# Scan and retention reworked, value centring in SBUF, and three reorderings in attention

**Trace summary.** How to read it: one execution, slowest core, us unless ns; L and a number is a source line. 1 busy time by engine, 2 the same in 40 slices (tenths; PEclk the granted TensorE clock), 3 DMA queues, 4 the chain that set the end, 5 groups by cost and what they waited for, 6 DMA issues and landing times.

```text
span 3919.3 us, 51980 instructions
## 1 busy us (share of the span) xinstructions
PE 3739.1 (95%) x22082; PEld 3010.0 (77%) x22082; DVE 2155.0 (55%) x3213; ACT 1487.3 (38%) x2555; POOL 100.2 (3%) x128
## 2 busy tenths in 40 slices
PE   8989899799999999999999999999999999999998
PEld 6688588686876777877777887888777778878886
DVE  6854645656443567467566445434565655454346
ACT  5733333135322344343355323223433553332233
POOL 0022000100000000000001000000000010000000
PEclk9999999899999999999999999999998999999999
DMA  3100123021331222323300233232232002322322
GB/s 141 60 3 4 60 87 106 13 97 65 102 113 49 78 89 81 103 87 106 96 1 17 65 97 102 92 100 89 90 108 71 1 17 90 101 98 89 104 88 79
DMA packets 90957, 297.52 MB, mean 76 GB/s; under 512 B 10084, under 2 KB 12644, under 8 KB 90213
## 3 DMA queue, kind: packets, MB, share of 16 engines
q1 hardware_dynamic: 88848, 286.50, 22.8%
q10 hardware_dynamic: 1876, 7.71, 0.5%
HBM read 292.07 MB, written 2.10 MB: 75 GB/s over the span
## 4 chain that ended last, share of the span: by engine, by line
PE 81%; DVE 12%; ACT 5%; issue 1%; POOL 0%; DMA 0%; SPq 0%; DVEq 0%; ACTq 0%
PE ps L639 21%; PE ps L641 20%; PE ps L640 20%; PE ps L1204 3%; DVE wlo L2077 2%; ACT whi L1359 2%; PE ps L1214 2%; PE psl L1223 2%; DVE ftm L2093 2%; PE ps L1223 1%; PE ps L778 1%; PE ps L662 1%; PE ps L664 1%; PE ps L663 1%; PE ps L783 1%
## 5 line engine op out<-in xcount | busy, mean ns | idle before, releaser
L2077 DVE TENSOR_TENSOR wlo<-wraw,whi 128x1024 fp32r<-128x1024 f32 (+5 forms) x603 | 664.1, 1103 | 1279.2 <-ACT whi L1359 1274.2
L1359 ACT ACTIVATE whi<-wraw 128x1024 fp32r<-128x1024 f32 (+5 forms) x603 | 577.9, 959 | 1279.7 <-PE ps L641 1196.2
L639 PE MATMUL ps<-HH,whi 128*128 128x512 f32 x1880 | 747.3, 398 | 10.7 <-DVE HL L2658 4.7
L640 PE MATMUL ps<-HL,whi 128*128 128x512 f32 x1880 | 735.2, 391 | 0.0
L641 PE MATMUL ps<-HH,wlo 128*128 128x512 f32 x1880 | 734.9, 391 | 0.0
L639 PEld LDWEIGHTS ps<-HH,whi 128*128 128x128 f32 x1880 | 354.8, 189 | 95.4 <-DVE HL L2658 8.1
L640 PEld LDWEIGHTS ps<-HL,whi 128*128 128x128 f32 x1880 | 355.0, 189 | 78.9 <-issue 5.8
L641 PEld LDWEIGHTS ps<-HH,wlo 128*128 128x128 f32 x1880 | 354.8, 189 | 74.8
L639 PE MATMUL ps<-HBh,whi 128*128 128x512 f32 x816 | 323.9, 397 | 8.8 <-DVE HBl L2658 6.3
L640 PE MATMUL ps<-HBl,whi 128*128 128x512 f32 x816 | 319.2, 391 | 0.0
L641 PE MATMUL ps<-HBh,wlo 128*128 128x512 f32 x816 | 319.2, 391 | 0.0
(11 more groups left out here) (648 smaller groups left out, 6172.1 us busy)
## 6 DMA issues: line engine op xcount, KB each, us to landing
wraw<-in_w_ff SPq DMA_DIRECT2D x88, 512.0 KB, 3.4
wraw<-in_w_bg SPq DMA_DIRECT2D x48, 512.0 KB, 3.5
wraw<-in_ffn_up SPq DMA_DIRECT2D x44, 512.0 KB, 3.2
wraw<-in_w_z SPq DMA_DIRECT2D x36, 512.0 KB, 3.2
wraw<-in_w_gate SPq DMA_DIRECT2D x32, 512.0 KB, 3.2
wraw<-in_w_br SPq DMA_DIRECT2D x32, 512.0 KB, 3.2
wraw<-in_w_rw SPq DMA_DIRECT2D x26, 512.0 KB, 3.3
wraw<-in_w_mam SPq DMA_DIRECT2D x24, 512.0 KB, 3.2
```

The source lines that it names most:

```text
L639: MM(b[0:m, :], hi[:, k, c0:c0 + m], x[0], start=(start and k == 0), stop=False)
L640: MM(b[0:m, :], hi[:, k, c0:c0 + m], x[1], start=False, stop=False)
L1359: ACTV(W.pair_of(n)[0], W.raw_of(n), ACT.Copy).then_inc(*up("act", "whi", n))
L2077: TT(l, W.raw_of(n), h.bitcast(F32), SUB).then_inc(*up("dve", "wlo", n))
```

**Starting point.**

| what | value |
|---|---|
| time, median of three runs (lowest to highest) | 3918.88 us (3918.01 to 3919.12) |
| time of the profiled execution | 3921.18 us |
| its span | 3919.3 us |
| busy share of TensorE, VectorE, ScalarE, GpSimd | 95%, 55%, 38%, 3% |
| scan, 694 to 790 us: TensorE busy, VectorE busy, granted clock | 72.31 us, 65.63 us, 0.82 |
| tail of retention, 1258 to 1287 us: TensorE busy, granted clock | 24.09 us, 0.88 |
| end of the first attention layer's projection, 1920 to 1972 us: TensorE busy, granted clock | 44.74 us, 0.82 |

**Reference program.**

```python
def mamba2_branch(...):                       # chunked scan, a_cum/decay per head
    decay = exp(where(causal, a_cum[l] - a_cum[s], -inf))
    y_diag = einsum('bclsgh,bcsghp->bclghp', (cm @ bm)[..., None] * decay, xs * dt)
    y_off  = einsum('bclgn,bcghpn,bclgh->bclghp', cm, prev_state, exp(a_cum))
    y = (y_diag + y_off + xs * d_skip) * silu(z)
    return rms_norm(y, norm_w)

def retention_branch(q, k, v, g, norm_w, cos, sin):   # 8 heads, qk dim 64, v dim 128
    y = (rotary(q) @ rotary(k).T * decay) @ v          # written in chunks, same sum
    yc = y - mean(y, axis=-1)                          # head_norm, over a head's 128 values
    y = yc * lax.rsqrt(mean(yc * yc, axis=-1) + EPS) * norm_w
    return silu(g) * y

def hybrid_layer(x, ...):                     # twice
    z = rmsnorm(x, mix_norm) @ w_in
    o_a = nsa_attention(...); o_b = swa_sink_attention(...)
    o_c = mla_attention(c_cq, c_ckv, c_kpe, ...)   # rmsnorm(cq), rmsnorm(ckv), one rotated k_pe
                                                   # joined to the keys of all 8 heads
    x = x + (g_a*(o_a @ w_a) + g_b*(o_b @ w_b) + g_c*(o_c @ w_c)) @ w_out
    ...
```

**Patch.** In the scan, the skip factors are multiplied in by ScalarE, the product with the decay comes one group later in VectorE's order, the two small transposes are made earlier, and TensorE no longer waits for all engines at the start. In retention, keys are not padded with zeros to 128 partitions: two heads of one tile are multiplied from its two halves of 64 partitions, in pairs. The values are centred per token and head in SBUF before they are used, so the mean of the output is not taken; the squares are summed between the scores, and the normalization runs between the projection tiles, with a float32r product of a high and a low part. In attention, the latents' norms are applied before the last quarter of the value projection has ended, the weight splits that follow it come after the values, PSUM banks of outputs are released one to two groups later, and ScalarE issues two DMAs for the rotated key part where GpSimd copied it.

```diff
-                for s in due("pe", *ends("mb")):
+                for s in due("pe", ("act", "xbc", 15)):
...
+                def scores(p, jb):
+                    n, banks = S - 128 * jb, [bank("rs", 2 * p + i, jb) for i in range(2)]
+                    for s in due("pe", ("dve", "rope", "rqk", 7)):
                         pe.wait_ge(*s)
-                    MM(by[:, 128 * jb:S], RV[:, jb, 128 * h:128 * h + 128], rpb[i % 4][:, 0:n], start=(jb == 0),
-                       stop=(jb == 3)).then_inc(*up("pe", "ry", i))
-                    if jb == 3:
-                        PS.let("ry", h)
-
-                for i in range(32 + 3):
-                    if i < 32:
-                        h, jb = i // 4, i % 4
-                        n = S - 128 * jb
-                        b = bank("rs", i)
-                        for s in due("pe", ("dve", "rope", "rqk", 7)):
+                    for i, lo, sl in halves:
+                        MM(banks[i][:, 0:n], RK[p][sl, 128 * jb:128 * jb + 128], RQ[p][sl, 128 * jb:S], start=True,
+                           stop=True).then_inc(*up("pe", "rs", 2 * p + i, jb))
...
+                def values(p, jb):
+                    n = S - 128 * jb
+                    for h in (2 * p, 2 * p + 1):
+                        by = bank("ry", h, hold=True) if jb == 0 else PS.slots[PS.at["ry", h]]
...
-                for h in range(8):
-                    b = bank("rm", h)
-                    for s in due("pe", *ends("rs")):
+                def y_norm(h):
+                    b = bank("rn", h)
+                    for s in due("pe", ("dve", "rvl")):
                         pe.wait_ge(*s)
-                    MM(b, C("ones"), Yt[h], start=True, stop=True).then_inc(*up("pe", "rm", h))
-                    if h:
-                        y_sum(h - 1)
-                y_sum(7)
-                for h in range(8):
-                    b = bank("rn", h)
-                    for s in due("pe", ("dve", "rvr")):
-                        pe.wait_ge(*s)
...
-                    MM(b, row(h), VRr, start=True, stop=True).then_inc(*up("pe", "rn", h))
+                    MM(b, RSEL[0:48, h:h + 1].to_broadcast([48, 128]), VR2[0:48, :], start=True,
+                       stop=True).then_inc(*up("pe", "rn", h))
+
+                steps = [(p, jb) for p in range(4) for jb in range(4)]
+                for t in range(16 + 2):
+                    if t < 16:
+                        scores(*steps[t])
+                    if t >= 2:
+                        values(*steps[t - 2])
+                    if t >= 8 and t % 4 == 0 and t < 17:
+                        y_sum(t // 2 - 4)
+                        y_sum(t // 2 - 3)
+                here("pe", "end", "rs")
+                for j in range(8):
+                    tile(("rg", j), "w_ret", (8 + j,), 8, H, hn)
+                    if j == 0:
+                        y_sum(6)
+                        y_sum(7)
+                    if j >= 2:
+                        y_norm(j - 2)
+                y_norm(6)
+                y_norm(7)
...
+                        for key in [k for k, n in over if n]:
+                            PS.let("ob", *key)
+                        over = [(k, 1) for k, n in over if not n]
...
-                        PS.let("ob", *x[0]["key"])
+                        over.append((x[0]["key"], 0))
...
+                    for need in due("act", ("pe", "xd", c, 1)):
+                        act.wait_ge(*need)
+                    for j in range(8):
+                        ins = ACTV(xs3[:, j, 128 * c:128 * c + 128], xs3[:, j, 128 * c:128 * c + 128], ACT.Copy,
+                                   scale=P("ssm_d", j))
+                    ins.then_inc(*up("act", "dx", c))
...
+                    ACTV(rtm[h % 4], PS.of("ry", h), ACT.Square).then_inc(*up("act", "rsq", h))
...
-                    hi(st + "t", "w", kg)
+                    if kg < 3:
+                        hi(st + "t", "w", kg)
                     next(steps, None)
+                    if kg == 2:
+                        ACTV(TDUM[0], ZERO, ACT.Sigmoid)
...
+                hi(st + "t", "w", 3)
+                ACTV(TDUM[1], ZERO, ACT.Exp)
...
+                x4, kpe = KALL.rearrange("p (j i n) -> p j i n", j=4, i=2), ZC[0]
+                for i, rs in enumerate((slice(64, 96), slice(0, 32))):
+                    load(x4[rs, :, i, :], "kpe%d" % i, bmid(kpe[rs, :], 4), l)
...
-                hi(st, "q", 0)
                 for j in range(4):
                     both((st, "k", j), KH, j, 1.0)
-                hi(st, "k")
...
+                    def decayed(g):
+                        for need in due("dve", ("act", "seg", c, g), ("dve", "cb", c)):
+                            dve.wait_ge(*need)
+                        TT(r3(MMt[g], 128), r3(MMt[g], 128), bmid(CB[:, 128 * g:128 * g + 128], 4),
+                           MUL).then_inc(*up("dve", "M", c, g))
...
-                        for need in due("dve", ("act", "seg", c, g)):
-                            dve.wait_ge(*need)
-                        TT(r3(M, 128), r3(M, 128), bmid(CB[:, 128 * g:128 * g + 128], 4), MUL).then_inc(*up("dve", "M", c, g))
+                        if g:
+                            decayed(g - 1)
+                    decayed(3)
...
+                def centre(g, c):
+                    m, v = RM[:, 16 * g + 4 * c:16 * g + 4 * c + 4], r3(RV[:, c, 512 * g:512 * g + 512], 128)
+                    for need in due("dve", ("act", "rv%d" % g, c)):
+                        dve.wait_ge(*need)
+                    RED(m, v, AXX, ALU.add).then_inc(*up("dve"))
+                    for need in due("dve", OWN):
+                        dve.wait_ge(*need)
+                    TS(m, m, -1.0 / 128, None, MUL).then_inc(*up("dve"))
+                    for need in due("dve", OWN):
+                        dve.wait_ge(*need)
+                    TT(v, v, bc(m, 128), ADD).then_inc(*up("dve", "rv%d" % g, c))
...
+                for kg in range(4):
+                    lo("rv0", "w", kg)
+                for kg in range(4):
+                    lo("rv1", "w", kg)
+                    centre(0, kg)
...
+                        if t in (2, 3, 6, 7):
+                            centre(1, (t - 2) % 4 if t < 4 else t - 4)
...
-                for n, wname in enumerate(("c_q_norm_2", "c_kv_norm_2")):
-                    for need in due("dve", ("pe", "nb", l, n)):
-                        dve.wait_ge(*need)
-                    for k in range(2):
-                        z = ZC[1 + 2 * n + k]
-                        ins = STT(z, z, P(wname, 2 * l + k), PS.of("nb", l, n), MUL, MUL)
-                    ins.then_inc(*up("dve", "nz", l, n))
-                    PS.free(("nb", l, n), ("dve", "nz", l, n))
+                    if kg == 2:
+                        for n, wname in enumerate(("c_q_norm_2", "c_kv_norm_2")):
+                            for need in due("dve", ("pe", "nb", l, n)):
...
-                for j in range(8):
-                    ins = GTS(xt[j][:, cs], xt[j][:, cs], P("ssm_d", j), None, MUL)
-                ins.then_inc(*up("pool", "dx", c))
...
-                GCP(x4[64:96, :, 0, :], bmid(kpe[64:96, :], 4))
-                GCP(x4[0:32, :, 1, :], bmid(kpe[0:32, :], 4)).then_inc(*up("pool", "kpe", l))
+                    ins = nc.gpsimd.memset(y4[32:64, :, 1, :], 0.0)
+                ins.then_inc(*up("pool", "pad", l))
```

More of the change, by code:

```diff
@@ L447, in build @@
             Dc = tiles(RC)
[L448 to L450 removed]
+            RQ, RK = tiles(sb(c1, "rq", 4 * S)), tiles(sb(c1, "rk2", 4 * S))
             RV = sb(c1, "rv", 4 * 1024).rearrange("p (c n) -> p c n", c=4)
[L452 to L454 removed]
+            rtm, rpb = tiles(sb(c1, "rtm", 4 * S)), tiles(sb(c1, "rpb", 6 * S))
+            VRr, VR2, RSEL, RM = sb(c1, "VRr", S), sb(c1, "VR2", S, dt=F32R), sb(c1, "rsel", 16, dt=F32R), sb(c1, "rvm", 32)
+            RG = RQ + RK
         RR = sb(ctx, "RR", S)
@@ L894, in mamba @@
                     tile(("mam", j), "w_mam", (j,), 8, H, hn)
-                for i, src in enumerate((DT, AC)):
-                    b = bank("dtT", i)
-                    for s in due("pe", ("dve", "ac", 3)):
-                        pe.wait_ge(*s)
-                    for c in range(4):
-                        ins = TR(b[:, 16 * c:16 * c + 16], src[:, 128 * c:128 * c + 128], C("ident")[0:16, 0:16])
-                    ins.then_inc(*up("pe", "dtT", i))
+                    if j != 16:
+                        continue
+                    for i, src in enumerate((DT, AC)):
+                        b = bank("dtT", i)
+                        for s in due("pe", ("dve", "ac", 3)):
+                            pe.wait_ge(*s)
+                        for c in range(4):
+                            ins = TR(b[:, 16 * c:16 * c + 16], src[:, 128 * c:128 * c + 128], C("ident")[0:16, 0:16])
+                        ins.then_inc(*up("pe", "dtT", i))
                 here("pe", "end", "mb")
-                for s in due("pe", *ends("mb")):
```

(158 more changed lines are left out.)

47 lines of the change are left out of this document (15 added, 32 removed).

**Forecast.** TensorE, busy 95% of the span, was taken as the bound, so only its instructions and its waits on other engines count. Savings of 18 + 22 + 14 = 54 us gave 3865 us, 8 times in 10 between 3845 and 3888 us.

**Effect.** Change in run time: -1.4%.

The changed kernel takes 3864.18 us (median of four runs, 3862.28 to 3867.75). Against the kernel before, measured beside it, the ratio is 0.9862 with a 95% interval of 0.9843 to 0.9881, so it is 1.4% faster. One of the four executions of the kernel before took 11203.87 us and is left out of the ratio. TensorE is busy 3717.0 us (96%), 22.1 us less than before, and idles 31 us less.

What follows compares the result with a forecast made beforehand.

Steps and rivals of the forecast that it cites:

- 18 us for the scan: Scan: VectorE's waits for ScalarE and GpSimd and the engines' meeting ahead go, after some 3 us of new waits; 18 us.
- 22 us for retention: Retention: mean's products, broadcasts with their idle time and scores give 24 us, less some 2 us of new waits.
- 14 us for attention: Attention, two layers: norms and a weight split leave the chain and VectorE's slow writes shrink; 7 us a layer.
- VectorE's wait of 11.1 us for ScalarE's exponential: Scan: 16 waits, 11.1 us in all, on the chain; the delayed multiply lets VectorE do the next group meanwhile.
- its wait of 9.5 us for GpSimd's skip product: Scan: a 9.5 us wait of VectorE on the chain; ScalarE has room for the product early in each chunk.
- the meeting of engines ahead of the scan: Ahead of the scan: counted together with VectorE's two waits in the 18 us, with no size of its own.
- less idle to lift the granted clock of 0.82 in the scan: Scan: less idle should raise the granted clock of 0.82; not sized separately, covered by the range.
- the broadcasts and the idle time ahead of them: Retention: fp32 broadcast of 9.3 us and 4.4 us of idle become float32r between projection tiles, about 2 us.
- 4 us for scores multiplied in pairs: Retention: scores, 22.0 us of overlapping durations, may run partly two 64-row halves at a time; 4 us, an estimate.
- the later release of the PSUM banks: Attention: releasing the banks later was said to cost little; no gain was counted for it.
- The other attention terms: Attention: norms (1.98 and 0.67 us) and a weight split leave the chain, VectorE's 2.28 us writes shrink; 7 us a layer.
- The way to the other side: Scan and retention: ScalarE becomes the wait, PSUM banks return too late, the 54 us are eaten; 3930 us, slower 0.02.

**Why the prediction was right in its total, and where it was wrong.**

The prediction was 3865 us, a sum of 18 us for the scan, 22 us for retention and 14 us for attention. The kernel takes 3864.18 us, ratio 0.9862 (0.9843 to 0.9881). The cause is that three stretches lost the waits in which TensorE stood idle for other engines, and retention lost products on TensorE besides: 17.1 us for the scan with its approach, 22.1 us in retention, 19.0 us in attention, by stretches of the two traces, less 4.7 us elsewhere. Of the 53.5 us by which the profiled span shrank, 31 us are idle time of TensorE and 22 us busy time, 16 us of the latter in retention. The total is closer than its terms, and that is partly luck.

**Scan: the size held, its two parts did not.** The prediction added VectorE's wait of 11.1 us for ScalarE's exponential and its wait of 9.5 us for GpSimd's skip product as two separate terms, took off some 3 us for new waits, and came to 18 us. With the whole scan put back, the kernel took 17.6 us more (3881.78 us), so the size is right. Its make-up is not: the stretch itself lost 14.8 us of those 20.6 us, so some 6 us came back as other waits, and the meeting of engines ahead of the scan, for which the sum left almost nothing, made up for it with 2.3 us. That figure is rough, as five other kernels with this start began the scan at 693.7 to 695.1 us, against 693.0 us.

Nor are the parts independent. The scan's stretch was 92.8 us with all of the scan put back, 90.3 us with only the multiply delayed, 84.8 us with only the skip product moved, and 78.4 us with both changes. The delay is worth 2.5 us beside the late skip product and 6.4 us beside the early one; the skip product is worth 8.0 us alone and 11.9 us with the delay. Some caution is due: the changed scan, left as it is, took 76.8 us in one of the other kernels and 78.4 us in another, and the 92.8 us include the smaller edits of the scan. The delay removes the whole wait of 11.1 us from VectorE's list either way, yet gives less: the time goes into the next wait of the chain. VectorE's wait for TensorE's product with the state was 1.0 us before, 6.7 us with the delay and the late skip product, and 5.0 us with both changes.

The prediction expected less idle to lift the granted clock of 0.82 in the scan. It hardly did: with TensorE's idle time there down from 22 to 12 us the clock is 0.83, and with the delay and the late skip product it is 0.76, where TensorE was busy 74.3 us on the products that took 71.1 us before. That this lower clock took a part of the delay's gain there is argued and not shown, since no run held the clock fixed.

**Which engine does the skip product does not matter, its start does.** The prediction put the gain down to ScalarE's having room for it early in each chunk; only the early start counts. With the product left on GpSimd but started behind the chunk's input transposes, the kernel took 3865.98 us, 1.8 us more than the changed kernel and within noise; with GpSimd started behind the state products, as before, 3879.80 us. The 4.7 to 5.2 us that GpSimd needs for a chunk stood between the state products and VectorE's next operation.

**Retention: the sum held, its terms only in part.** The prediction took 8.6 us for the mean's products, about 12 us for the broadcasts and the idle time ahead of them, 4 us for scores multiplied in pairs, less 2 us for new waits: 22 us. The stretch went from 111.1 to 89.0 us, 22.1 us. The mean's products, 8.6 us, are gone. The broadcasts went from 9.3 to 3.5 us of busy time, where 2 us were predicted, and their 4.4 us wait is gone; behind that wait the old ones began at a granted clock of 0.50 (1276.4 to 1280.0 us), while in the changed kernel the clock is 1.00 through the whole stretch. A wait of 2.5 us for the squares, which the prediction did not count, is gone too.

The term that was sized wrong is that of the scores. By the distance from one start to the next, a pair of heads with 512 columns takes 1.06 us, where two single products took 0.86 us each; over all four lengths a pair of heads takes 2.98 us in place of 4.3 us, some 5.3 us for four pairs. But the value products between them became slower: those of two heads with 512 columns take 1.92 us, where they took 1.72 us before, and the other lengths lose 0.2 us each as well, some 3 us over sixteen steps. So the pairing gives about 2 us and not the 4 us of the prediction, and the uncounted wait for the squares filled the gap: here the sum is luck. That the change between products of 64 and of 128 partitions costs the 0.2 us is likely but was not tried alone. In these rows of the changed kernel's timeline a pair of scores and, further on, two value products of 512 columns are each followed by the next start, 1.06 us and 1.92 us later:

```profile
1167.34 1.13 PE L1004 MATMUL ps<-rq,rk 64*128 64x512 f32 x4
1168.40 1.13 PE L1013 MATMUL ps<-rpb,rv 128*128 128x256 f32 x4
...
1171.58 1.98 PE L1013 MATMUL ps<-rpb,rv 128*128 128x512 f32 x4
1173.50 0.49 PE L1004 MATMUL ps<-rq,rk 64*128 64x128 f32 x4
```

By the page "TensorEngine Tiling (Array Packing)" of the Trainium skill, section "Available Configurations", the array splits into two tiles of 64 rows. The trace's products of 64 partitions agree with that, and two of them overlap, but in part only: 1.06 us is 62% of 1.72 us, not half.

The order of the tail carries 10.4 us of the gain: with the new arithmetic and the old order the kernel took 3874.58 us. There TensorE stood idle for 7.0 us before the broadcasts, for root, reciprocal and split, and ran the broadcasts behind it in 3.75 us, about twice as long as eight products at 0.23 us, at a granted clock of 0.50 (1.2 GHz). In return the stretch of scores and values grew from 36.3 to 40.0 us, because six of the eight sums of squares, 1.9 us a pair, now lie in it, and waits of 0.7 and 1.2 us where one of 1.1 us stood. The prediction kept the cost of these sums, which fits, and took 2 us for new waits, which is about 1 us too much.

**Attention: the step that failed.** The prediction said that the later release of the PSUM banks that hold attention outputs costs little and gave it no gain. It is worth 9.2 us: with the release alone put back the kernel took 3873.33 us. The first two attentions' scores then span 141.3 and 139.5 us, as before the change (141.3 and 140.1 us), and 135.7 and 135.8 us with the later release. In the kernel's code the ring goes round its seven banks in turn and passes over those that are held; who draws a bank waits for its last reader. When an output bank was released at the end of its group, the next transposes drew it and waited until VectorE had read the outputs, 3.1 us a layer at one line and 1.7 us at two others; released one to two groups later, it is drawn when that reading is over. These waits stood in the trace of before, under TensorE's waits for VectorE's output rows (total us, times, longest), and the prediction passed over them:

```profile
PE ps L1214 <- DVE tmp L2971: 3.1, 2, 1.6
...
PE ps L1254 <- DVE oab L2971: 1.1, 1, 1.1
...
PE ps L1204 <- DVE oab L2982: 0.6, 1, 0.6
```

The other attention terms were sized too high. The prediction took the latents' norms and a weight split from the path to the first scores and, with VectorE's writes that were slow beside GpSimd's key copies, counted 7 us a layer. The path to the first scores became 2.7 us shorter a layer: TensorE's wait went from 4.6 to 1.9 us, since the values' copies still stand behind the last product. From the end of the first two attentions to the last score of the latent one, 1.8 and 1.9 us went; this part was read from the traces only and not tried alone. Together these are 4.6 us a layer. So two misses, a release of 9.2 us left out and about 4.8 us too much for the rest, partly cancelled, by luck.

**The way to the other side did not come.** In the prediction's worst case ScalarE became the wait with its added work. In the scan it is busy 25.97 of 78.9 us, and VectorE waits for its exponentials nowhere in the list of larger waits.

**What to carry to other kernels.**

Two waits that follow each other on one engine are not two terms of a sum: removing one hands part of its time to the next wait, so size them as a pair, or put back each of them alone. Where a small product holds up a chain, look first at which event starts it, and only then at which engine runs it. In a ring that goes round its buffers and passes over those that are held, the place of the release is a dependency: read the waits of its next taker, and place the release where the last reader will be done by the time that the buffer is drawn.

**What was not expected of the hardware.**

GpSimd slowed VectorE in one place and hardly in another. In the kernel before, two operations of VectorE took 2.28 and 2.27 us while GpSimd copied the keys (1.96 and 2.26 us), where like ones took 0.68 us beside GpSimd's memset of 1.8 us just ahead. The first is one of the four in VectorE's first row here, which take 2.77 us together where GpSimd does not copy:

```profile
2107.90 1.80 POOL L3219 MEMSET QALL<- 32x2048 f32 x1
2109.75 1.96 POOL L3220 COPY KALL<-MG 32x2048 f32<-32x2048 f32 x1
2111.75 2.26 POOL L3221 COPY KALL<-MG 32x2048 f32<-32x2048 f32 x1
```

```profile
2107.88 4.37 DVE L2135 TENSOR_TENSOR QALL<-tmp 32x512 f32<-32x512 f32 x4
2112.28 2.27 DVE L2129 TENSOR_TENSOR tmp<-tmp,ropes 128x512 f32<-128x512 f32 x1
```

The page "SBUF — State Buffer" of the Trainium skill, section "Who interferes with whom", states that a VectorE instruction with two SBUF inputs contends with a GpSimd instruction that reads SBUF and not with one that only writes it. The two slow operations have both inputs in SBUF, so the copies and the memsets agree. In the scan with the skip product left on GpSimd and started early, GpSimd's 32 multiplies read SBUF too, of 0.69 us each on average, and VectorE's products with the decay stayed at 0.685 us. What loss there is shows on GpSimd, 21.5 us for the multiplies against 19.3 us at the late start, and in one VectorE operation of 0.58 us in place of 0.43 us.
